# A causal mask written into the score banks by VectorE instead of added by TensorE products

## The edit

The mask tile grows to three blocks of 128 columns: mask, zeros, mask. For pairs 1 to 3 VectorE waits until ScalarE's exponential has read the banks of the pair before, and then copies the three blocks into banks 4 and 5. The scores of these pairs wait for that copy and add to it (`start=False`), and the four mask products are left out. Pair 0 stays as it was. In VectorE's queue the copy stands ahead of the split of piece `i = 6` for pair 1, and behind the first convolution half of `i = 8` and `i = 10` for pairs 2 and 3, ahead of the softplus.

```diff
-        mask_s = sb("mask_s", [P, P], BF16)
+        mask_z = sb("mask_z", [P, 3 * P], BF16)
+        mask_s = mask_z[:, 0:P]
...
-            for t, base in ((mask_m, 0), (mask_s, -1)):
-                pool.affine_select(out=t[:], in_=t[:], compare_op=ALU.is_ge, fill=NEG, base=base,
+            for t, base in ((mask_m[:], 0), (mask_s, -1), (mask_z[:, 2 * P:], -1)):
+                pool.affine_select(out=t, in_=t, compare_op=ALU.is_ge, fill=NEG, base=base,
                                    pattern=[[1, P]], channel_multiplier=-1).then_inc(consts, 1)
...
+                def set_masks(p):
+
+                    dve.wait_ge(aT_ready, 4 * l + p)
+                    dve.tensor_copy(ps[:, 4:6, 0:384],
+                                    mask_z[:].rearrange("p (o t) -> p o t", o=1).to_broadcast([P, 2, 3 * P])
+                                    ).then_inc(masks_set, 1)
+
...
+                        if i == 6:
+                            set_masks(1)
                         if i < 13 and i not in (8, 10):
                             split_upto(n + i + 3)
...
                             convolve(0, 0)
                         if i == 10:
                             convolve(1, 0)
+                        if i in (8, 10):
+                            set_masks(i // 2 - 2)
                         if i % 2 == 0 and 4 <= i <= 10:
                             soft(i // 2 - 2)
...
                 def pair_scores(p):
                     if p == 0:
                         pe.wait_ge(cols_out, 4 * l + 2)
+                    else:
+                        pe.wait_ge(masks_set, 3 * l + p)
                     heads = [(slice(64 * a, 64 * a + 64), ps[:, 4 + a, :]) for a in range(2)]
                     for s, z in heads:
-                        pe.matmul(z[:, 0:256], ksT[s, p, 0:P], qsT[s, p, :], start=True, stop=False,
+                        pe.matmul(z[:, 0:256], ksT[s, p, 0:P], qsT[s, p, :], start=p == 0, stop=False,
                                   skip_group_check=True)
                     for s, z in heads:
-                        pe.matmul(z[:, 256:384], ksT[s, p, P:], qsT[s, p, P:], start=False,
-                                  stop=False, skip_group_check=True)
-                    for s, z in heads:
+                        ins = pe.matmul(z[:, 256:384], ksT[s, p, P:], qsT[s, p, P:], start=False,
+                                        stop=False, skip_group_check=True)
+                    for s, z in heads if p == 0 else ():
                         for c in (0, 256):
-                            ins = pe.matmul(z[:, c:c + P], ident_b[:], mask_s[:], start=False,
+                            ins = pe.matmul(z[:, c:c + P], ident_b[:], mask_s, start=False,
                                             stop=False, skip_group_check=True)
                     ins.then_inc(z_ps, 1)
```

More of the change, by code:

```diff
@@ L297, in trunk @@
         z_ps = sem("z_ps")
+        masks_set = sem("masks_set")
         lnz_ready = sem("lnz_ready")
@@ L515, in _ @@
                                pattern=[[-1, P]], channel_multiplier=1).then_inc(ident_ready, 1)
-            for t, v in ((ident_b, 0.0), (mask_m, 0.0), (mask_s, 0.0),
+            for t, v in ((ident_b, 0.0), (mask_m, 0.0), (mask_z, 0.0),
                          (tri_neg, -1.0), (tri, 1.0)):
@@ L532, in _ @@
             pool.tensor_copy(iota[:], iota_i[:]).then_inc(consts, 1)
-            pool.wait_ge(consts, 8)
+            pool.wait_ge(consts, 9)
             pool.tensor_scalar(neg1[:], ones[:], -1.0, None, ALU.mult).then_inc(consts, 1)
@@ L687, in _ @@
                         ).then_inc(picked_in, 16)
-        CONSTS = 10
+        CONSTS = 11
         SMALL = 16 * 5
```

## The computation

```python
def _stick_breaking_attention(q, k, v):
    # q, k, v: (1, 8, 256, 64)
    ...
        z = jnp.einsum('bhtd,bhsd->bhts', q_blk, k_blk) * scale
        strict = s_idx < t_idx
        log_beta = jax.nn.log_sigmoid(z)
        log_rest = jnp.where(strict, jax.nn.log_sigmoid(-z), 0.0)
        rev = lax.cumsum(log_rest, axis=3, reverse=True)
        after = jnp.pad(rev[..., 1:], ((0, 0), (0, 0), (0, 0), (0, 1)))
        a = jnp.exp(jnp.where(strict, log_beta + after, -jnp.inf))
        outs.append(jnp.einsum('bhts,bhse->bhte', a, v_blk))
    ...
```

## Where the time went without the edit

| | |
|---|---|
| Time, median of 3 runs | 1420.46 us (1419.41 to 1420.55) |
| The profiled execution: its time, its span | 1420.34 us, 1418.5 us |
| TensorE matmul busy | 1406.9 us, 99% of the span |
| VectorE busy | 1141.0 us, 80% |
| ScalarE busy | 1006.3 us, 71% |
| Chain of waits, by engine | PE 97%, DVE 1%, ACT 1% |
| Granted TensorE clock, mean | 0.999 |

### Its profile

One profiled execution on the slowest core, in us unless ns is written; L12 is line 12 of the kernel. 1 busy time (PEld: TensorE's weight loads), 2 busy tenths in 40 slices (PEclk: granted clock), 3 DMA queues, 4 the chain that ended last, 5 costly groups with the idle time before them and its releaser, 6 DMA issues.

```text
span 1418.5 us, 19026 instructions
## 1 busy us (share of the span) xinstructions
PE 1406.9 (99%) x7007; PEld 1185.5 (84%) x7007; DVE 1141.0 (80%) x854; ACT 1006.3 (71%) x866; POOL 161.4 (11%) x195
## 2 busy tenths in 40 slices
PE   9999999999999999999999999999999999999997
PEld 9988888889988888888888888888888888888885
DVE  6677554457587888888898988888888898888997
ACT  6877533445887777777777777777777777777775
POOL 2210000000101999500000000000000000002000
PEclk9999999999999999999999999999999999999999
DMA  9845655564544899999999999999999999999993
GB/s 352 268 153 191 215 198 178 176 195 152 183 149 144 325 394 397 392 395 385 364 383 393 370 380 392 382 369 390 382 361 385 392 370 380 382 389 376 394 394 135
DMA packets 188546, 447.04 MB, mean 315 GB/s; under 512 B 7736, under 2 KB 9920, under 8 KB 188496
## 3 DMA queue, kind: packets, MB, share of 16 engines
q1 hardware_dynamic: 184048, 431.12, 83.3%
q0 software_dynamic: 3440, 11.58, 2.2%
q10 hardware_dynamic: 1008, 3.67, 0.6%
HBM read 435.84 MB, written 10.49 MB: 315 GB/s over the span
## 4 chain that ended last, share of the span: by engine, by line
PE 97%; DVE 1%; ACT 1%; issue 0%; DMA 0%; SPq 0%; DVEq 0%; ACTq 0%
PE ps L1754 90%; PE ps L2290 2%; PE ps L2253 0%; PE ps L1786 0%; PE ps L1989 0%; PE ps L2113 0%; PE ps L1878 0%; DMA raw<-in_w_in_dram 0%; PE ps L2240 0%; ACT whi L709 0%; PE ps L1942 0%; PE ps L1775 0%; PE ps L1880 0%; DVE ssc L1380 0%; DVE y L1393 0%
## 5 line engine op out<-in xcount | busy, mean ns | idle before, releaser
L1169 DVE TENSOR_TENSOR wlo<-raw,whi 128x2048 fp32r<-128x2048 f32 x401 | 917.9, 2293 | 209.0 <-ACT whi L709 207.6
L709 ACT ACTIVATE whi<-raw 128x2048 fp32r<-128x2048 f32 x402 | 771.3, 1919 | 345.6 <-PE ps L1754 339.4
L1754 PE MATMUL ps<-whi,xT_hi 128*128 128x512 f32 (+1 forms) x1232 | 485.9, 394 | 0.3
L1754 PE MATMUL ps<-wlo,xT_hi 128*128 128x512 f32 (+1 forms) x1232 | 479.7, 389 | 0.0
L1754 PE MATMUL ps<-whi,xT_lo 128*128 128x512 f32 (+1 forms) x1232 | 478.8, 389 | 0.0
L1754 PEld LDWEIGHTS ps<-wlo,xT_hi 128*128 128x128 f32 x1232 | 231.2, 188 | 48.7
L1754 PEld LDWEIGHTS ps<-whi,xT_hi 128*128 128x128 f32 x1232 | 231.4, 188 | 46.6 <-issue 1.1
L1754 PEld LDWEIGHTS ps<-whi,xT_lo 128*128 128x128 f32 x1232 | 231.6, 188 | 44.9
L1754 PE MATMUL ps<-whi,hid_hi 128*128 128x512 f32 x536 | 210.2, 392 | 0.0
L1754 PE MATMUL ps<-wlo,hid_hi 128*128 128x512 f32 x536 | 208.8, 390 | 0.0
L1754 PE MATMUL ps<-whi,hid_lo 128*128 128x512 f32 x536 | 208.7, 389 | 0.0
(11 more groups left out here) (286 smaller groups left out, 904.8 us busy)
## 6 DMA issues: line engine op xcount, KB each, us to landing
raw<-in_moe_w_gate_dram SPq DMA_DIRECT2D x112, 1024.0 KB, 7.2
raw<-in_moe_w_up_dram SPq DMA_DIRECT2D x112, 1024.0 KB, 7.3
raw<-in_moe_w_down_dram SPq DMA_DIRECT2D x112, 1024.0 KB, 7.3
raw<-in_w_in_dram SPq DMA_DIRECT2D x25, 1024.0 KB, 5.6
raw<-in_ffn_w_gate_dram SPq DMA_DIRECT2D x10, 1024.0 KB, 5.0
raw<-in_ffn_w_up_dram SPq DMA_DIRECT2D x10, 1024.0 KB, 5.1
raw<-in_ffn_w_down_dram SPq DMA_DIRECT2D x10, 1024.0 KB, 4.9
raw<-in_w_out_dram SPq DMA_DIRECT2D x8, 1024.0 KB, 5.1
```

Source lines behind the costliest of these rows:

```text
L709: act.activation(whi[:, i % NSPLIT, :], raw[:, i % NRAW, :], ACT.Copy).then_inc(hi_ready, 1)
L1169: dve.tensor_tensor(wlo[:, i % NSPLIT, :], raw[:, i % NRAW, :], whi[:, i % NSPLIT, :].bitcast(F32), ALU.subtract).then_inc(lo_ready, 1)
L1754: ins = pe.matmul(acc, lhs, rhs, start=start and m == 0, stop=stop and m == 2, skip_group_check=True)
```

## Timing with the edit

The edit cost 1.2% of the run time.

The changed kernel takes 1437.57 us (median of 4 runs, 1435.81 to 1437.86) against 1420.07 us for the kernel before (median of 4 runs, with one run more than in the table above): ratio 1.0121, 95% interval 1.0108 to 1.0134, slower by 17.5 us. The profiled execution took 1437.7 us with a span of 1435.9 us, against a span of 1418.5 us. The forecast was 1432.5 us with a range of 1429 to 1435: slower, as expected, but by 17.5 us instead of 12.

What follows compares the result with a forecast made beforehand. TensorE was taken to set the end over most of the span. Pair 3's 6.4 us less pair 1's 0.33 gave about 6.1 us per layer, 12.2 in all: 1420.5 to 1432.7 us; predicted 1432.5, range 1429 to 1435.

Steps and rivals of the forecast that it cites:

- The delay by queue order: Mixers of both layers: copies behind convolution halves make pair 2's scores 1.1 us late, pair 3's 6.4 us; 12.2 us in all.
- pair 1's saving of 0.33 us: Pair 1 in each layer: VectorE is idle there, so dropping the four mask products takes 0.33 us off.
- The copy's price: VectorE's mask write of 128x768 elements: about 0.95 us, taken from the nearest row of that size, 0.96 us.
- The step that failed: Scores of pairs 2 and 3 after the wait: priced at 0.85 us (0.63 and 0.22), as in the kernel before.
- Nothing absorbs the delay: Behind pair 3's scores: logarithm, sums and stick norm hang on them, so the 6.4 us lateness stays.
- The strongest counter-case: VectorE reaches the writes before TensorE, no stall, six mask groups saved: 1418.5 us; chance of faster 0.02.
- The price of 0.33 us: Four mask products of a pair on the chain of waits: 0.33 us, six groups 2.0 us if never waited for.

## Review

### Why the forecast had the direction and the delay right, and the size wrong

- **Main cause.** The mask copies for pairs 2 and 3 were put in VectorE's queue behind a convolution half, and TensorE's scores wait for them, 12.2 us in four waits, the longest 5.5 us; on top of the wait TensorE then works at half clock for some microseconds. With the same copies placed ahead of the convolutions no wait for them is left and the kernel took 1420.24 us, against 1420.2 us before the change. The copies and the adding to banks that VectorE wrote, taken together with the mask products saved, come out at nothing that can be measured.
- **The delay by queue order: right.** The forecast laid the queues side by side: TensorE wants pair 3's bank at 84 us in layer 0, and VectorE's convolution half ends at 88.7 us. It had pair 2's scores 1.1 us late, pair 3's 6.4 us late because pair 2's lateness moves VectorE's queue too, pair 1's saving of 0.33 us, so 6.1 us per layer and 12.2 us in all. With zero products put in front of TensorE's waits, which kept its clock at 1.00, the changed kernel took 1432.64 us, 12.4 us over before; in that trace ScalarE's split behind the mixer projections of layer 1 starts at 424.16 us instead of 411.92, 12.2 us late. That the four waits of the changed kernel also add up to 12.2 us is chance: the mask products saved come off them, and the slow products come on top.
- **The copy's price: right.** The forecast took 0.95 us from a VectorE operation of the same size; it measured 0.95.
- **The step that failed: products priced at full clock after an idle stretch.** The forecast added 0.85 us for the scores and left the 24 projection products behind them at their old length. In the changed kernel the granted clock fell from 1.00 to 0.50 (2.4 to 1.2 GHz), in layer 0 while TensorE waited and in layer 1 just after it had started again, and did not return at once. On the chain this is, in layer 0, 1.65 instead of 0.85 us for pair 3's scores and 7.88 instead of 5.53 for the products behind; in layer 1, 1.26 instead of 0.85 for pair 2's scores, 1.32 instead of 0.85 for pair 3's and 6.87 instead of 5.54 for the products behind: 0.80 + 2.35 + 0.41 + 0.47 + 1.33 = 5.36 us. With the forecast's 12.2 that makes 17.6 us, against a measured difference of 17.5.
- **How much of it is the clock.** With the zero products in the waits the same five stretches, at clock 1.00, took 0.93, 5.64, 0.97, 0.92 and 5.64 us on the chain. Against these the changed kernel is 0.72 + 2.24 + 0.29 + 0.40 + 1.23 = 4.88 us slower, and the measured times differ by 4.9 us. So the half clock is 4.9 of the 5.36 us; the other 0.5 us stands at full clock too, in scores that start behind a wait and in the products that no longer follow mask products.
- **The page that bears on it.** The Trainium skill, "TensorE: Matmul & The Clock Gate", section "What's actually happening", says that the throttled state at 1.2 GHz is the default and that activity releases the engine from it. By that rule, the trace agrees: in layer 0 the granted clock was 0.50 from 88 to 96 us, behind a wait that began at 84.9 us, and 1.00 again from 98 us, when TensorE had been at work since 90.39 us.
- **Nothing absorbs the delay: right for the delay, not for all of the slow products.** The delay at the end of layer 1's mixer projections, 17.4 us in the changed kernel, is the difference of the spans, 1435.9 against 1418.5 us. But half clock ahead of a wait cost nothing. In layer 1 TensorE ran at 0.50 behind pair 2's scores (394 to 397 us) and reached pair 3's wait 16.3 us after these scores had started, where it was 14.8 us in layer 0; its wait there was 4.28 us and not 5.46.
- **The strongest counter-case did not happen.** It was that VectorE reaches its copies before TensorE needs them, six mask groups of 0.33 us are saved and 1418.5 us results. The placement ahead of the convolutions has no waits left, and its profiled execution took 1418.99 us, but the medians show no gain. The price of 0.33 us was too high as well: in that trace a layer gains about 0.4 us and not 1.0, because the projection products behind the scores take 0.14 to 0.15 us longer where no mask products stand between. The forecast uses that price once per layer for pair 1, so little hangs on it there.
- **How the loss splits.** With pair 3's mask back on TensorE, and the copies kept for pairs 1 and 2, the kernel took 1422.2 us: pair 3 makes up about 15.4 of the 17.5 us. With TensorE only waiting for the convolution halves, without any copy, it took 1434.64 us: most of the loss needs no copy at all. The remaining 2.9 us hold the copies that lengthen the wait, less the mask products saved, and a different stretch at half clock; they were not split further.

### What to carry to other kernels

When work moves from the busiest engine to one that runs its queue in order, find the moment at which the consumer wants it and the moment at which the producer's queue gets there; here six copies of 0.95 us left the time at 1420.24 us at one place in the queue, as before the change, and at 1437.57 us at another. When such a comparison shows TensorE standing idle for several microseconds, price the products behind the wait at half clock as well: here this added 4.9 us to a delay of about 12. If the wait cannot be avoided, cheap products that nobody reads can keep the clock up, but they leave the wait itself, as the 1432.64 us of the kernel with zero products in its waits show.

### What the runs showed of the hardware that was not expected

- The clock did not always fall in the idle stretch. In layer 0 of the changed kernel it fell to 0.50 between 86 and 87 us, in a wait that began at 84.9 us. In layer 1 it stayed at 1.00 through the wait of 4.28 us and was at 0.50 only after 414 us, when the scores had started at 413.77. The kernel in which TensorE waits for the convolution halves without copies has both cases with the layers changed over: 1.00 up to the end of a wait of 4.79 us in layer 0, and 0.50 from 406.5 us, about 1.6 us after the wait began, in layer 1.
- The wait of 1.2 us for pair 2 was followed by granted clock 0.50 in layer 1 of the changed kernel, but not in layer 0 of it, nor at the same place of layer 1 when pair 3's mask was back on TensorE. With zero products in front of the waits, an idle rest of 1.45 us at pair 3 left the clock at 1.00. Whether a short wait costs clock could not be told from its length alone.
- After the long waits the slow stretch differed too: the 24 products behind took 7.88 us in layer 0 and 6.87 us in layer 1 of the same execution, against 5.54 us before the change.
- Zero products of 128x128 in bf16 ran at 0.058 us each in a row of 72 (4.18 us), while the four mask products of a pair took 0.33 us on the chain, 0.083 us each.
